# One core, hybrid decoder layer with experts: last block's down product in whole fp32, index copies ahead of waits, three final residuals on TensorE

**Trace summary.** One profiled execution on the slowest core, in us unless ns is written; L12 is line 12 of the kernel. 1 busy time (PEld: TensorE's weight loads), 2 busy tenths in 40 slices (PEclk: granted clock), 3 DMA queues, 4 the chain that ended last, 5 costly groups with the idle time before them and its releaser, 6 DMA issues.

```text
span 2462.5 us, 41094 instructions
## 1 busy us (share of the span) xinstructions
PE 2314.9 (94%) x10680; PEld 1748.9 (71%) x10681; DVE 1436.3 (58%) x2219; ACT 1311.4 (53%) x2086; POOL 494.3 (20%) x484
## 2 busy tenths in 40 slices
PE   6899999999999998998998998999999999999993
PEld 6777888997777777884464676777777776776772
DVE  6567411104555553164266576787777877777775
ACT  5158411115666664100241476777777776776774
POOL 0000000000000000000010244444444443444442
PEclk8999999999999999999999999999999999999997
DMA  7111122210111112765050699979899899899996
GB/s 270 39 47 48 52 68 69 82 39 18 44 52 44 35 43 103 268 211 183 0 202 10 215 299 379 328 190 281 246 301 339 251 303 321 257 303 365 291 294 202
DMA packets 175275, 436.69 MB, mean 177 GB/s; under 512 B 11825, under 2 KB 100042, under 8 KB 157530
## 3 DMA queue, kind: packets, MB, share of 16 engines
q1 hardware_dynamic: 134842, 277.42, 30.5%
q0 software_dynamic: 40144, 158.12, 23.2%
q10 hardware_dynamic: 208, 0.07, 0.0%
HBM read 356.63 MB, written 79.46 MB: 177 GB/s over the span
## 4 chain that ended last, share of the span: by engine, by line
PE 73%; DMA 9%; DVE 5%; issue 5%; ACTq 3%; ACT 3%; DVEq 1%; SPq 0%; POOLq 0%; POOL 0%
PE PS L761 17%; PE PS L762 16%; PE PS L763 16%; DMA W<-in_w_e_dram 6%; PE PS L1157 4%; PE PS L993 4%; PE PS L897 3%; PE PS L947 3%; PE PS L1130 2%; PE PS L1044 2%; ACTq L523 2%; DMA moe_sum_dram<-yo,sidx 2%; PE PS L925 1%; PE PS L1051 1%; PE PS L842 1%
## 5 line engine op out<-in xcount | busy, mean ns | idle before, releaser
L1851 DVE TENSOR_TENSOR W13l<-W,W13h 128x1024 fp32r<-128x1024 f32 x408 | 488.0, 1220 | 64.7 <-ACT W13h L1495 63.3
L1495 ACT ACTIVATE W13h<-W 128x1024 fp32r x404 | 415.2, 1054 | 52.8 <-DMA W<-in_w_e_dram 49.1
L761 PE MATMUL PS<-W13h,xTh 128*128 128x512 f32 x808 | 328.7, 407 | 31.8 <-DVE xTl L1851 29.9
L761 PE MATMUL PS<-hH,Wh 128*128 128x512 f32 x768 | 316.9, 413 | 6.8 <-DVE Wl L1626 6.7
L763 PE MATMUL PS<-W13h,xTl 128*128 128x512 f32 x808 | 320.7, 397 | 0.0
L762 PE MATMUL PS<-W13l,xTh 128*128 128x512 f32 x808 | 319.5, 395 | 0.0
L763 PE MATMUL PS<-hH,Wl 128*128 128x512 f32 x768 | 301.3, 392 | 0.0
L762 PE MATMUL PS<-hL,Wh 128*128 128x512 f32 x768 | 301.2, 392 | 0.0
L1626 DVE TENSOR_TENSOR Wl<-Wraw,Wh 128x1024 fp32r<-128x1024 f32 x64 | 78.1, 1223 | 241.9 <-ACT Wh L1214 241.6
L726 POOL DMA_INDIRECT moe_sum_dram<-yo,sidx x101 | 186.3, 1844 | 159.1 <-DMA moe_sum_dram<-yo,sidx 57.5
L1157 PE MATMUL PS<-W,hTf 128*128 x404 | 206.9, 593 | 0.0
(11 more groups left out here) (327 smaller groups left out, 4095.3 us busy)
## 6 DMA issues: line engine op xcount, KB each, us to landing
W<-in_w_e_dram SPq DMA_DIRECT2D x192, 1024.0 KB, 9.2
Wraw<-in_w_in_dram SPq DMA_DIRECT2D x56, 512.0 KB, 3.7
AW<-in_w_ada_dram POOLq DMA_DIRECT2D x8, 2048.0 KB, 13.4
AW<-in_w_ada_dram SPq DMA_DIRECT2D x8, 1024.0 KB, 19.6
XS<-in_x_dram SPq DMA_DIRECT2D x4, 1024.0 KB, 8.3
Wraw<-in_w_proj_rnn_dram SPq DMA_DIRECT2D x8, 512.0 KB, 3.5
gated_dram<-gateT POOLq DMA_DIRECT2D x8, 512.0 KB, 3.5
heads_hi_dram<-oTh POOLq DMA_DIRECT2D x8, 512.0 KB, 2.9
```

The lines of the kernel that those rows point to most:

```text
L761: pe.matmul(dst, lh, rh, start=first, stop=False)
L1495: act.activation(W13h[:, b, :, 2 * c:2 * c + 2, :], W13[:, ds(par, 1), :, 2 * c:2 * c + 2, :].rearrange("p o w k n -> p (o w) k n"), ACT.C ...
L1851: dve.tensor_tensor(out_, whole, exact.bitcast(fp32), ALU.subtract).then_inc(s, 1)
```

**Timings so far.**

- time, median of 3 runs: 2459.64 us (2459.36 to 2460.05)
- the profiled execution: time: 2464.14 us
- the profiled execution: span: 2462.5 us
- mean granted clock of TensorE: 0.976
- TensorE busy: 2314.9 us (94%)
- VectorE busy: 1436.3 us (58%)
- ScalarE busy: 1311.4 us (53%)
- GpSimd busy: 494.3 us (20%)
- last block's last matmul begins: 2423.29 us
- first load of the sums is issued: 2433.52 us
- first load of the sums has landed, VectorE begins on it: 2438.14 us

**Computes.**

```python
def moe_ffn(...):
    ...
    def body(acc, blk):
        tok, wt, e = blk
        xb = x_pad[tok]
        hb = jax.nn.silu(xb @ w1_e[e]) * (xb @ w3_e[e])
        yb = (hb @ w2_e[e]) * wt[:, None].astype(xb.dtype)
        return acc.at[tok].add(yb.astype(acc.dtype)), None
    ...
    return acc[:T] + shared
...
        y = moe_ffn(h.reshape(B * S, D), ...).reshape(B, S, D)
        x = x + gt2 * rms_norm(y, g_post_ffn[l])
```

**Change tried.** For the last block, the third product is made of four whole fp32 matmuls: ScalarE copies both halves of the transposed hidden rows in fp32 (hTe, hTf), and W2h, hTl and W2l are not made. On GpSimd the copy of the indices of a sum (sidx) stands ahead of the wait for `yo`, in every block. At the end, for tiles 1, 3 and 5, TensorE puts Y (times the identity) into PSUM and adds diag(1/rms) times the scaled tile; VectorE makes the three diagonals, and ScalarE copies the results to FG, that of tile t after the squares of tile t + 2. VectorE leaves out its addition for these tiles.

```diff
--- before.py
+++ after.py
@@ -120,6 +120,8 @@
         hbr = at("hbr", TMP + 41.5, [P, FE])
         hTh = at("hTh", TMP + 42.5, [P, P], f32r)
         hTf = at("hTf", TMP + 42.5 + .5, [P, P])
+        hTe = at("hTe", TMP + 8, [P, P])
+        dgr = at("dgr", TMP, [P, 3, P])
         W2s = at("W2s", 112, [P, FT, D])
         hb = at("hb", TMP + 46, [P, 2, FE])
         hbT = at("hbT", 120, [P, TT, FT, P])
@@ -380,6 +382,9 @@
 
 
         s_out_ready = sem("s_out_ready")
+        s_scale_ready = sem("s_scale_ready")
+        s_scaled_mul = sem("s_scaled_mul")
+        s_out_copied = sem("s_out_copied")
 
         s_out_stored = sem("s_out_stored")
 
@@ -397,6 +402,8 @@
             yield vr1, 3 * KT, a["g_subln"]
 
         N_ROWS, N_LATER = 8, 4 + 4
+        BY_PE = (1, 3, 5)
+        BY_PE_PAIR = (0, 1, 3)
         s_turn = {e: sem(f"s_turn_{e.name}") for e in (nc.sync.engine, nc.scalar.engine, nc.vector.engine,
                                                         nc.tensor.engine, nc.gpsimd.engine)}
 
@@ -624,11 +631,15 @@
             next_down(NE - 3, 1)
 
             pairs_n = sp.value_load(pendi[0:1, NE:NE + 1], min_val=1, max_val=NBLK // 2)
+            hold(sp, s_wl, 8 * pairs_n + 8)
             hold(sp, ro["st"], 32 * pairs_n + 48)
             for t in range(TT):
                 sp.dma_start(FS[:, t, :], acc[t * P:(t + 1) * P, :]).then_inc(s_sum_loaded[t // 2], 16)
             for t in range(TT):
-                sp.wait_ge(s_out_ready, t + 1)
+                if t in BY_PE:
+                    sp.wait_ge(s_out_copied, BY_PE.index(t) + 1)
+                else:
+                    sp.wait_ge(s_out_ready, t + 1 - sum(u < t for u in BY_PE))
                 sp.dma_start(out[0, t * P:(t + 1) * P, :], FG[:, t, :]).then_inc(s_out_stored, 16)
             sp.wait_ge(s_out_stored, 16 * TT)
             for b in range(2):
@@ -719,8 +730,8 @@
 
             def add(g, b, done):
 
+                lq(pool.tensor_copy(sidx[:, b:b + 1], tokT[:, ds(g, 1)]))
                 hold(pool, ro["ya"], g + 2)
-                lq(pool.tensor_copy(sidx[:, b:b + 1], tokT[:, ds(g, 1)]))
                 if done is not None:
                     hold(pool, ro["st"], done)
                 pool.indirect_dma_start(acc, bass.IndirectOffsetOnAxis(sidx[:, b:b + 1], 0), yo[:, b, :], None,
@@ -1182,7 +1193,32 @@
                     turn_rows(g + 1, j, 16 * i + 32)
                     block_down(g - 1)
             turn_block(2 * np_)
-            block_down(2 * np_)
+
+            def last_down(g):
+                par = expert_raw(pe, g)
+                hold(pe, s_hh, 2 * g + 2)
+                hold(pe, ro["ya"], g + 1)
+                for half in range(2):
+                    n = slice(half * HALF, (half + 1) * HALF)
+                    for f, h in enumerate((hTe, hTf)):
+                        last = pe.matmul(PS[:, 4 + half, :], h[:, :], W2[:, ds(par, 1), f, n].rearrange("p o n -> p (o n)"),
+                                         start=(f == 0), stop=(f == FT - 1))
+                last.then_inc(ro["dn"], 1)
+
+            last_down(2 * np_)
+
+            def halves(p):
+                return [(PS[:, 2 * p + half, :], slice(half * HALF, (half + 1) * HALF)) for half in range(2)]
+
+            hold(pe, s_xl, 4 * np_ + 4)
+            for t, p in zip(BY_PE, BY_PE_PAIR):
+                for dst, n in halves(p):
+                    pe.matmul(dst, ident[:, :], Y[:, t, n], start=True, stop=False)
+            for j, (t, p) in enumerate(zip(BY_PE, BY_PE_PAIR)):
+                pe.wait_ge(s_scale_ready, j + 1)
+                for dst, n in halves(p):
+                    last = pe.matmul(dst, dgr[:, j, :], FG[:, t, n], start=False, stop=True)
+                last.then_inc(s_scaled_mul, 1)
 
         @block.scalar
         def _(act):
@@ -1528,10 +1564,16 @@
                 gate_block(g, b)
                 rows_exact(g + 1)
                 up_exact((here, None), 1 - b, [3])
-                hidden_exact(g)
-                down_exact(down, g)
                 if more:
+                    hidden_exact(g)
+                    down_exact(down, g)
                     up_exact(up_, b, [0], g + 1)
+                else:
+                    loaded(s_down_loaded, down[1], 16)
+                    hold(act, ro["dn"], g + 1)
+                    hold(act, ro["hT"], g + 1)
+                    act.activation(hTf[:, :], PS[:, 6, P:2 * P], ACT.Copy).then_inc(s_hh, 1)
+                    act.activation(hTe[:, :], PS[:, 6, 0:P], ACT.Copy).then_inc(s_hh, 1)
 
                 outputs(g - 1, 1 - b, 16 * g)
                 if more:
@@ -1549,6 +1591,7 @@
             tail(2 * np1 + 1, 1)
             tail(2 * np1 + 2, 0, more=False)
             outputs(2 * np1 + 2, 0, 32 * np1 + 48)
+            hold(act, s_xl, 4 * np1 + 8)
             step(act.activation(junk[:, 0:1], eps[:, 0:1], ACT.Sqrt))
             for t in range(TT):
                 act.wait_ge(s_sum_loaded[t // 2], 32)
@@ -1556,6 +1599,10 @@
                 if t % 2:
                     act.activation(rms[:, t - 1:t + 1], ss[:, t - 1:t + 1], ACT.Sqrt, scale=1.0 / D,
                                    bias=eps[:, 0:1]).then_inc(s_rms, 1)
+                if t >= 3 and t - 2 in BY_PE:
+                    j = BY_PE.index(t - 2)
+                    act.wait_ge(s_scaled_mul, j + 1)
+                    act.activation(FG[:, t - 2, :], pair(BY_PE_PAIR[j]), ACT.Copy).then_inc(s_out_copied, 1)
 
         @block.vector
         def _(dve):
@@ -2076,9 +2123,6 @@
                     hidden_block(g, 1 - j)
                     rows_rest(g + 1, j)
                     up_rest(up_, g + 1, j, range(2, 4))
-            hidden_rest(2 * np_)
-            down_rest(expert_raw(dve, 2 * np_), 2 * np_)
-
             def scaled(t):
                 dve.wait_ge(s_sum_loaded[t // 2], 32)
                 link(dve.tensor_tensor(FG[:, t, :], FS[:, t, :], ROWS[:, 3, :], ALU.mult), wait=False)
@@ -2087,6 +2131,11 @@
                 if t % 2 == 0:
                     dve.wait_ge(s_rms, 12 + t // 2 + 1)
                     link(dve.reciprocal(rstd[:, t:t + 2], rms[:, t:t + 2]))
+                    if t + 1 in BY_PE:
+                        dve.tensor_scalar(dgr[:, BY_PE.index(t + 1), :], ident[:, :], rstd[:, t + 1:t + 2], None, ALU.mult)\
+                            .then_inc(s_scale_ready, 1)
+                if t in BY_PE:
+                    return
                 stt(out=FG[:, t, :], in0=FG[:, t, :], scalar=rstd[:, t:t + 1], in1=Y[:, t, :],
                     op0=ALU.mult, op1=ALU.add).then_inc(s_out_ready, 1)
```

**Effect.** The edit cost 0.83% of the run time.

The change makes the kernel slower: 2478.35 us (median of 6 runs, 2473.50 to 2487.03) against 2458.05 us (6 runs, 2455.52 to 2460.05). The ratio is 1.0083, 95% interval 1.0062 to 1.0104. The profiled execution of after is one of its quicker ones (2473.73 us, span 2472.1 us), and that of before (2464.14 us) is slower than all of its six, so the two traces show a difference of 9.6 us in span, about half of the difference of the medians. In a later comparison one execution of the kernel before (5980 us) and one of an experiment (8728 us) took several times the usual time; they are left out of the ratios.

A forecast was written before the change was run, and what follows sets the result against it. TensorE was taken to pace the expert loop, and after it a chain of copy, sum, sum, load and finish to set the end. 2459.6 - 2.1 (before the sums) - 0.1 (finish) = 2457.4 us, range 2454.2 to 2459.4.

The forecast's parts named there:

- lies in waiting time there: Expert loop, GpSimd: the earlier index copy falls in waiting time while TensorE sets the pace; no term in the sum.
- The other side: Finish products run longer, stores pile up, or earlier sums disturb loop weight loads: 2461.5 us (over 0.2% slower: 4%).
- Before the sums: After the loop: W2h copy gone (1.0 us) and index ready, the last but one sum leaves 2.1 us sooner.
- The last sum waits for the one before: End: last sum again waits for the previous to land (6.43 us); TensorE's product (3.4 us) and copy are ready earlier.
- The finish: Finish: VectorE drops three additions, but TensorE at clock 0.50 and ScalarE's copies delay the last roots; gain about 0.1 us.

**Why the prediction was wrong.**

**The main cause.** The time forecast was 2457.4 us, and 2478.35 us was measured, 1.0083 times before. The cause is the index copy on GpSimd that was put ahead of the wait for yo. With it alone the kernel took 2476.42 us (ratio 1.0064, 1.0047 to 1.0080); with all of the change but it, 2459.84 us (0.9996). Without a copy between yo (ScalarE's copy of a block's result) and the sum, the indirect DMA that adds a block's rows to the sums leaves about 0.9 us sooner. In more blocks (10 to 13 and not 2, of 98) its first packets then come just ahead of, or at the start of, a register read, with which VectorE fetches an expert number from SBUF between its work on one block's hidden rows and xTl, the remainder of the next block's transposed rows. The read then takes up to 1.46 us where its median is 0.31, xTl starts late by just as much, and TensorE, which sets the pace, waits: 38.6 us for xTl in all and not 29.9. With the read moved to the start of the block, the kernel took 2448.04 us with the early copy and 2447.67 us without it: the cost of 16 us was gone, to within a few microseconds. The late starts add up to 8.3 us more than before in the traces, of the 12.2 us by which the loop grew; how the rest came about was not followed.

**The step that failed: "lies in waiting time there".** The prediction gave the early index copy in the loop no term in the sum, since GpSimd waits there for yo anyway. That GpSimd was idle is true, and this is why the copy's time had become part of the spacing: it held the launch of each sum back. To take work out of an idle engine's wait moved a transfer in all 101 blocks, and the sum should have had a term for what that transfer would then meet. With a second, useless copy behind the wait, which launches the sums as late as before, the kernel with the early copy was back at 1.0009 times before (0.9997 to 1.0021).

**The other side, named too small.** The forecast did name "the earlier sums disturb the weight loads" as a way to be slower, with 2461.5 us. The direction was right, the victim was another. ScalarE's waits for weights went from 49.1 to 55.0 us in the traces, and to 59.8 us with the early copy alone. But with the early copy and the read moved they were still 59.2 us, and that kernel was 28.4 us faster, so they are not what cost the time. These waits before (top), and with the early copy and the read moved:

```profile
ACT W13h L1495 <- DMA W<-in_w_e_dram: 49.1, 25, 4.1
```

```profile
ACT W13h L1495 <- DMA W<-in_w_e_dram: 59.2, 25, 4.1
```

**Before the sums: 2.1 us was forecast, 0.9 us came.** The forecast took 1.0 us for ScalarE's missing W2h copy and 1.1 us for an index that is ready ahead of yo. ScalarE did start its copy of yo sooner, 0.84 us after the last transposes began and not 2.00 us. But the launch came 0.88 us sooner (3.71 against 4.59 us): GpSimd was still issuing the gather until 0.56 us after yo was ready, and the index copy and its 1.1 us of waiting came behind that. The forecast counted the index as ready without looking at what stands ahead of it on its engine.

**The last sum waits for the one before: right.** It was forecast that TensorE's new product, and yo after it, would be ready before the last but one sum has landed. It took 7.15 us from launch to launch, 7.23 before. TensorE's whole fp32 product took 3.7 us (2428.62 to 2432.32) where 3.4 was forecast, and yo was ready at 2433.63, 3.7 us ahead of the launch.

**The finish: 0.1 us forecast, 0.2 us came.** The mechanism was right: ScalarE waits for TensorE's product (3.92 us for tile 1) and copies it before it goes on squaring, so the last roots come late, and the saved additions of VectorE buy next to nothing. The clock was off in part: 0.50 for tile 1 but 0.98 for the next two. So VectorE's last addition ended 0.7 us sooner, counted from the first loaded sums, where some 0.15 was forecast, of which the last stores gave most back (3.7 us from there to the end, 3.1 before).

Together the end gained 1.3 us in the trace, where 2.2 was forecast, and the loop lost 12.2 us in the traced runs and some 16 to 20 us by the medians, where nothing was forecast.

**What to carry to other kernels.**

An engine off the critical path still times the transfers that it launches. Before you take work out of its waits, ask when each transfer will start then, and which short steps of other engines that the timeline leaves out (register reads above all) it will fall on. A register that is needed late should be read early, where the engine has queued work to cover it: this alone was worth 12 us here. VectorE's two other register reads in a block show how this covers them: before, 64 of these 198 took over 0.4 us, and in block 21 one of 1.19 us (from 1612.31) ran while VectorE was busy with xTl and W13l. When the profile puts an engine's idleness down to "issue" with its inputs there, look in the code for a register read at that place, and in the view of its source line for how long it took.

**What the runs showed of the hardware.**

A read of one number from SBUF into a VectorE register is not free. The load took 0.31 us in the median of each of the eight traces, and 0.59 us (before and after) until the register instructions that check the number were done. Between two operations it was what xTl waited for last: with the read away, xTl (the remainder of the transposed rows) began 1.04 us behind the start of sgr (what ScalarE makes of the block's first product), where it had been 1.59. The Trainium skill, page "DMA: Bandwidth & Descriptors", section "Latency and other measured facts", gives a floor of about 600 ns for such a load. The load's own row is shorter here, 0.31 us; with the register instructions behind it, it comes near that.

The read can be held up while DMA packets move. Of VectorE's 2408 register reads in the loops of the eight traces, 125 had no packet in flight: none of these took over 0.32 us. Of the other 2283, 364 took over 0.5 us, up to 1.51 us. In the five traces with the read just ahead of xTl, xTl began over 0.3 us late in 29 blocks, and in none of them was GpSimd at work during the read; its row had ended 0.46 us before or earlier. So it is the transfer and not the engine that holds the read. VectorE's arithmetic on SBUF was not slowed (W13l 1220 ns in both). The Trainium skill, page "SBUF — State Buffer", section "SBUF: two separate sides", says that engine accesses and DMA have separate ports and cannot slow each other. The trace agrees for the operations; for the register read the measurement decides, and it was slowed. By which path it goes to SBUF, no run here shows.

What stays open: which part of the path the read and the packets share, and which packets of a sum hold it (the descriptors, the rows, or the index list), as no run varied it. Most reads with packets in flight were not held (1919 of 2283 took 0.5 us or less). The changed kernel's six executions spread over 13.5 us, and so did 20 executions of the kernel before in a later comparison (2455.34 to 2468.89), so the spread says nothing of the change.
